# Expert weights laid out in memory as the half experts stand in SBUF

### What does this kernel compute?

```python
def _expert_choice_ffn(xn, router_w, w_gate, w_up, w_down):
    B, T, D = xn.shape
    cap = EC_CAPACITY * T // N_EXPERTS
    probs = jax.nn.softmax(jnp.einsum('btd,de->bte', xn, router_w).astype(jnp.float32), axis=-1)
    gate, idx = lax.top_k(jnp.swapaxes(probs, 1, 2), cap)
    bidx = jnp.arange(B)[:, None, None]
    xg = xn[bidx, idx]
    h = jax.nn.silu(jnp.einsum('becd,edf->becf', xg, w_gate)) * jnp.einsum('becd,edf->becf', xg, w_up)
    y = jnp.einsum('becf,efd->becd', h, w_down) * gate[..., None].astype(xn.dtype)
    return jnp.zeros_like(xn).at[bidx, idx].add(y)

def reference(x, ...):          # DEPTH = 1
    h = x
    h = h + _hybrid_mixer(_rmsnorm(h, norm_mix_w[0]), w_in[0], conv_w[0], ..., w_out[0])
    h = h + _expert_choice_ffn(_rmsnorm(h, norm_ffn_w[0]), router_w[0],
                               expert_w_gate[0], expert_w_up[0], expert_w_down[0])
    return _rmsnorm(h, norm_final_w)
```

### Which lines change?

The host lays the three weight tensors out anew: for each half expert, `wgu` holds per partition the 16384 values of gate and up in the order of the buffer WGU, and `wdn` the 8192 values of WDN. The loads and the copies to `pre_gu` and `pre_dn` then move one contiguous run per partition (64 KB of f32 for gate and up, 32 KB for down), where before they moved rows of 1024 values (4 KB of f32). Gate and up of a half are now one transfer instead of two. Values, types, buffers, waits and the number of bytes are unchanged.

```diff
--- before.py
+++ after.py
@@ -98,9 +98,8 @@
     psc_d = din("pool_scT", [128, 4])
     wout_d = din("w_out", [D, D])
     rw_d = din("router_wP", [128, 128])
-    wg_d = din("wg", [E, D, FF])
-    wu_d = din("wu", [E, D, FF])
-    wd_d = din("wd", [E, FF, D])
+    wgu_d = din("wgu", [2 * E, 128, 16384])
+    wdn_d = din("wdn", [2 * E, 128, 8192])
     cst_d = {n: din("c_" + n, [128, 128]) for n in CONST_NAMES}
     iota_d = din("c_iota", [128, 256])
     tok_d = din("c_tok", [128, 32])
@@ -111,8 +110,8 @@
 
     xn_d = nc.dram_tensor("xn_rows", [T, D], BF16).ap()
     h_d = nc.dram_tensor("h_rows", [T, D], F32).ap()
-    pre_gu = nc.dram_tensor("pre_gu", [max(1, len(PRE)), 128, 2, 8, 1024], BF16).ap()
-    pre_dn = nc.dram_tensor("pre_dn", [max(1, len(PRE)), 128, 8, 1024], BF16).ap()
+    pre_gu = nc.dram_tensor("pre_gu", [max(1, len(PRE)), 128, 16384], BF16).ap()
+    pre_dn = nc.dram_tensor("pre_dn", [max(1, len(PRE)), 128, 8192], BF16).ap()
 
     es = ExitStack()
     with es:
@@ -1598,36 +1597,23 @@
                 e.wait_ge(S["du_ak" + c.d], 5 * t)
             e.tensor_tensor(out=c.EMS[:, :, :], in0=c.EM[:, :, :], in1=c.st[:, :].unsqueeze(1).to_broadcast([128, 4, 128]), op=ALU.mult).then_inc(S["du_ems" + c.d], 1)
 
-        def src_gu(u, gu):
-            w = wg_d if gu == 0 else wu_d
-            return w[u // 2].rearrange("(c p) f -> p c f", p=128)[:, :, (u % 2) * 1024:(u % 2 + 1) * 1024]
-
-        def src_dn(u):
-            return wd_d[u // 2, (u % 2) * 1024:(u % 2 + 1) * 1024, :].rearrange("(c p) d -> p c d", p=128)
-
         def pool_pre(e, j):
 
             u = PRE[j]
-            for gu in range(2):
-                e.dma_start(out=pre_gu[j, :, gu, :, :], in_=src_gu(u, gu)).then_inc(S["pre_done"], 16)
-            e.dma_start(out=pre_dn[j, :, :, :], in_=src_dn(u)).then_inc(S["pre_done"], 16)
+            e.dma_start(out=pre_gu[j], in_=wgu_d[u]).then_inc(S["pre_done"], 32)
+            e.dma_start(out=pre_dn[j], in_=wdn_d[u]).then_inc(S["pre_done"], 16)
 
         def load_gu(e, u):
             if u >= 3:
                 e.wait_ge(S["e_h"], 8 * (u - 3) + 8)
-            if u in PRE:
-                e.dma_start(out=WGU[u % 3][:, :, :, :].rearrange("p g c f -> p (g c f)"), in_=pre_gu[PRE.index(u)].rearrange("p g c f -> p (g c f)")).then_inc(WGU_IN[u % 3], 32)
-            else:
-                for gu in range(2):
-                    e.dma_start(out=WGU[u % 3][:, gu, :, :], in_=src_gu(u, gu)).then_inc(WGU_IN[u % 3], 16)
+            src = pre_gu[PRE.index(u)] if u in PRE else wgu_d[u]
+            e.dma_start(out=WGU[u % 3][:, :, :, :].rearrange("p g c f -> p (g c f)"), in_=src).then_inc(WGU_IN[u % 3], 32)
 
         def load_dn(e, u):
             if u >= 3:
                 e.wait_ge(S["e_dn"], 8 * (u - 3) + 8)
-            if u in PRE:
-                e.dma_start(out=WDN[u % 3][:, :, :].rearrange("p c d -> p (c d)"), in_=pre_dn[PRE.index(u)].rearrange("p c d -> p (c d)")).then_inc(WDN_IN[u % 3], 16)
-            else:
-                e.dma_start(out=WDN[u % 3][:, :, :], in_=src_dn(u)).then_inc(WDN_IN[u % 3], 16)
+            src = pre_dn[PRE.index(u)] if u in PRE else wdn_d[u]
+            e.dma_start(out=WDN[u % 3][:, :, :].rearrange("p c d -> p (c d)"), in_=src).then_inc(WDN_IN[u % 3], 16)
 
         def pool_stage3(e):
             pool_copies(e, ("o", 0))
@@ -1826,6 +1812,11 @@
     c = host_consts()
     f = lambda a: np.ascontiguousarray(np.asarray(a, dtype=np.float32))
     x = f(inputs["x"])
+
+    wgu = np.empty((E, 2, 128, 2, 8, 1024), np.float32)
+    for gu, name in enumerate(("expert_w_gate", "expert_w_up")):
+        wgu[:, :, :, gu] = f(inputs[name][0]).reshape(E, 8, 128, 2, 1024).transpose(0, 3, 2, 1, 4)
+    wdn = np.ascontiguousarray(f(inputs["expert_w_down"][0]).reshape(E, 2, 8, 128, 1024).transpose(0, 1, 3, 2, 4))
     shared = {
         "w_in": f(inputs["w_in"][0]),
         "conv_wP": f(np.asarray(inputs["conv_w"][0]).T.reshape(12, 128, 5).transpose(1, 0, 2).reshape(128, 60)),
@@ -1839,9 +1830,8 @@
         "pool_scT": f(np.asarray(inputs["pool_scale"][0]).reshape(4, 128).T),
         "w_out": f(inputs["w_out"][0]),
         "router_wP": f(np.asarray(inputs["router_w"][0]).reshape(8, 128, 16).transpose(1, 0, 2).reshape(128, 128)),
-        "wg": f(inputs["expert_w_gate"][0]),
-        "wu": f(inputs["expert_w_up"][0]),
-        "wd": f(inputs["expert_w_down"][0]),
+        "wgu": wgu.reshape(2 * E, 128, 16384),
+        "wdn": wdn.reshape(2 * E, 128, 8192),
         "c_iota": c["iota"],
         "c_tok": c["tok"],
         "c_invc": c["invc"],
```

### What does the profiler show before the change?

The page is one execution under the profiler, slowest core; times in us unless marked ns, Lnnn a source line. Parts: engine busy times, 40 slices in busy tenths (PEclk is TensorE's granted clock), DMA queues, the critical chain, the costliest instruction groups (busy, mean ns, idle before and its releaser), DMA issues.

```text
span 2239.5 us, 40612 instructions; the slowest of 8 cores (2195.8 to 2239.5 us)
## 1 busy us (share of the span) xinstructions
PE 1551.6 (69%) x15377; PEld 1120.2 (50%) x15377; DVE 866.3 (39%) x1839; ACT 644.9 (29%) x1291; POOL 463.8 (21%) x440
## 2 busy tenths in 40 slices
PE   1666876977878886884498757565856757758662
PEld 1322435867667675553376545444644545545441
DVE  2699663756565666435422202110211202111014
ACT  4567652433433433331121101010111101111004
POOL 1244013343244352111011101110111101111000
PEclk9988898989998997976699988787978988788886
DMA  8999999077576565998579999999999999999998
GB/s 195 116 104 116 106 107 100 3 81 91 60 88 77 67 72 84 241 247 155 100 192 161 226 167 219 178 216 176 214 189 206 223 170 220 226 167 223 171 168 322
DMA packets 134925, 349.38 MB, mean 156 GB/s; under 512 B 6736, under 2 KB 13776, under 8 KB 132176
## 3 DMA queue, kind: packets, MB, share of 16 engines
q0 software_dynamic: 117600, 297.97, 82.7%
q1 hardware_dynamic: 17136, 48.81, 6.6%
HBM read 517.85 MB, written 100.66 MB: 276 GB/s over the span
## 4 chain that ended last, share of the span: by engine, by line
PE 50%; another core or an unknown queue 15%; DVE 9%; issue 8%; DMA 8%; ACT 6%; SPq 2%; POOL 1%; DVEq 0%; ACTq 0%; POOLq 0%
PE ps L757 17%; PE ps L737 9%; PE ps L586 6%; DMA h_rows<-arena,idx 4%; DVE arena L1116 3%; PE ps L592 3%; PE ps L368 2%; PE ps L547 2%; DMA h_rows<-arena 1%; DMA xn_rows<-arena 1%; PE ps L422 1%; PE ps L659 1%; DMA arena<-h_rows 1%; PE ps L724 1%
## 5 line engine op out<-in xcount | busy, mean ns | idle before, releaser
L757 PE MATMUL ps<-arena 128*128 128x256 bf16 x4096 | 546.3, 293 | 295.8 <-DVE arena L1412 175.9
L757 PEld LDWEIGHTS ps<-arena 128*128 128x128 bf16 x4096 | 424.3, 105 | 419.9 <-issue 316.3
L1412 DVE TENSOR_TENSOR arena<-arena,ps 128x256 bf16<-128x256 f32 x256 | 107.4, 420 | 638.6 <-ACT arena L1036 638.6
L737 PE MATMUL ps<-arena 128*128 128x512 bf16 x1024 | 272.6, 395 | 33.4 <-DMA arena<-wd 29.3
L1036 ACT ACTIVATE arena<-ps 128x256 f32<-128x256 f32 x256 | 96.6, 385 | 601.8 <-PE ps L757 601.8
L586 PE MATMUL ps<-arena 64*64 64x128 f32 (+1 forms) x2560 | 165.2, 270 | 24.7 <-issue 18.8
L368 PE MATMUL ps<-arena 128*128 128x512 bf16 x512 | 138.1, 430 | 58.3 <-ACT arena L811 34.5
L737 PEld LDWEIGHTS ps<-arena 128*128 128x128 bf16 x1024 | 103.5, 102 | 117.8 <-issue 47.9
L586 PEld LDWEIGHTS ps<-arena 64*64 64x64 f32 x2560 | 134.3, 146 | 40.9 <-issue 36.8
L1116 DVE SCALAR_TENSOR_TENSOR arena<-arena,cw 128x2048 f32<-128x2048 f32 x48 | 135.9, 2831 | 9.4 <-ACT arena L813 4.8
L1431 DVE TENSOR_SCALAR arena<-ps,gate 128x512 f32<-128x512 f32 x32 | 22.5, 746 | 283.3 <-DMA h_rows<-arena,idx 281.6
(11 more groups left out here) (247 smaller groups left out, 2270.6 us busy)
## 6 DMA issues: line engine op xcount, KB each, us to landing
arena<-wg POOLq DMA_DIRECT2D x22, 2048.0 KB, 60.0
arena<-wu POOLq DMA_DIRECT2D x22, 2048.0 KB, 72.1
arena<-wd POOLq DMA_DIRECT2D x22, 2048.0 KB, 78.8
arena<-pre_gu POOLq DMA_DIRECT2D x10, 4096.0 KB, 77.2
pre_gu<-wg POOLq DMA_DIRECT2D x10, 2048.0 KB, 25.0
pre_gu<-wu POOLq DMA_DIRECT2D x10, 2048.0 KB, 43.6
pre_dn<-wd POOLq DMA_DIRECT2D x10, 2048.0 KB, 61.3
arena<-pre_dn POOLq DMA_DIRECT2D x10, 2048.0 KB, 70.4
```

The costliest lines, as they stand in the source:

```text
L737: op = e.matmul(pf(jc * 2 + half), HTT[:, fc, jc * 128:(jc + 1) * 128], WDN[u % 3][:, fc % 8, half * 512:(half + 1) * 512], start=(fc == 0 ...
L757: op = e.matmul(pf(hb)[:, gu * 256:(gu + 1) * 256], WGU[u % 3][:, gu, dc, (fc % 8) * 128:(fc % 8 + 1) * 128], XG[e_ % 2][:, dc, :], start= ...
L1412: e.tensor_tensor(out=HTT[:, fc, :], in0=SGs[fc % 2][:, :], in1=pf(4 + fc % 2)[:, 256:512], op=ALU.mult).then_inc(S["e_ht"], 1)
```

### What were the times without the change?

| | |
|---|---|
| time, median of 3 runs | 2221.37 us (2219.77 to 2228.61) |
| span of the profiled execution (slowest core) | 2239.5 us (cores from 2195.8) |
| TensorE busy | 1551.6 us, 69% |
| VectorE, ScalarE, GpSimd busy | 866.3, 644.9, 463.8 us |
| GpSimd's DMA queue | 117600 packets, 297.97 MB, 82.7% of 16 engines' span |
| hardware DMA queue | 17136 packets, 48.81 MB, 6.6% |
| HBM read, written | 517.85 MB, 100.66 MB |

### Did it help?

Slower: a run takes 0.97% more time than it did.

The changed kernel took 2244.78 us (median of 4 runs, 2238.14 to 2257.18) against 2221.66 us before (2219.77 to 2228.61): ratio 1.0097, 95% interval 1.0058 to 1.0136, so 13 to 30 us slower. The forecast was 2220 us and no change.

The account below looks back on a forecast made before the run. The prediction took the expert stage to be bound by the rate of weight transfers, near 326 GB/s read. It summed 2221 - 6 (better rate) + 5 (longer waits for stores) = 2220 us, range 2170 to 2262 us.

Parts of the forecast that it names:

- That the experts are bound by weight transfers: Expert stage, 1400 to 1600 us: DMA share 1.05, TensorE works 131.19 of 200 us, waits 118.5 us for wu, 29.3 for wd.
- That long descriptors move no more bytes per second, with 6 us put in for a slightly better rate: Direct expert loads: 277 MB stay near 326 GB/s, 850 us; 341 GB/s would save 38 us, 313 would lose 35.
- That the copies ahead of the experts are off the path, so nothing was put into the sum for them: Ten half experts copied ahead of the expert stage: claimed off the path, with no term in the sum.
- That long descriptors may take a larger part from the small transfers of the output stage, 0 to 25 us: Between scans and experts: if engines alternate by descriptor, first halves' loads delay small transfers 0 to 25 us; 5 us summed.
- The sum: Whole kernel: 2221 - 6 (slightly better rate) + 5 (longer waits for the stores) = 2220 us.
- That nothing is lost by one transfer for gate and up: Expert stage: TensorE's first product of a half waits for gate and up together anyway, so one transfer loses nothing.

### Why was the prediction wrong?

**The outcome and its cause.** The forecast was 2220 us and no change; the kernel took 2244.78 us against 2221.66 us, ratio 1.0097 (1.0058 to 1.0136), inside the range of 2170 to 2262 us but on the slower side. The main cause is that transfers of one 64 KB run per partition, made beside other work, hold up that work: the ten copies made during the mixer lengthen it by 14 us, and the first two loads of gate and up weights lengthen the output stage (from the first load of x behind the mixer to the last store of h_rows) by 17 us. The expert stage gave back 13 to 19 us, less than was lost. With the copies alone returned to reads of 4 KB the mixer ended at 877.4 us instead of 890.8 (876.9 before), and the time was 2223.27 us, ratio 0.999. With the two loads also in their old form and order the output stage went from 139.8 to 120.9 us (122.1 before), and the time was 0.9897 of before (0.9844 to 0.995, on a second chip). The other way round, the kernel before with only these two loads changed had its output stage grow to 139.3 us. These two loads changed in length, in order and from two transfers to one together, so for them the form is shown as the cause and not the length alone; for the copies the new order stayed, and each transfer was made as two of short reads.

**That the experts are bound by weight transfers: right.** The DMA share there was 1.05 before and 1.01 after, and TensorE waited 147.8 us for weights before, 133.3 us after.

**That long descriptors move no more bytes per second, with 6 us put in for a slightly better rate: the size was off.** The step took the copied halves, which had long runs already, as the ceiling (313 GB/s written, against 326 GB/s read by the 4 KB reads). The rate rose by 2%: the windows of 200 us from 1200 to 2000 us write 199 GB/s on average before and 203 after. From trace to trace the expert stage shrank by 31.0 us, but the traced execution of before was a long one. From the timed runs: with only the copies returned to 4 KB reads the cores averaged 2204.8 us in 8 runs, the kernel before 2202.6 us in 18 runs on the same chip. As that kernel's output stage was 17.7 us longer, its other stages gained about 2.2 - 17.7 = -15.5 us. With the copies and the first two loads both in 4 KB reads of the new order it was 2207.6 us in 8 runs, with an output stage 17.9 us longer: about 13 us. With the copies in 4 KB reads and the two loads exactly as before, 2200.5 against 2219.3 us on the second chip, about 19 us. An estimate of the gain is thus 13 to 19 us, where 6 had been put; it takes each output stage from one trace.

**That the copies ahead of the experts are off the path, so nothing was put into the sum for them: wrong, and the step that failed.** Nothing waits for the copies until the experts. But others share the engines with them: 13.9 us were lost, 13.4 of them came back with the copies in 4 KB reads. In the scans (350 to 850 us) the only other DMA traffic is that of instructions. The largest group of TensorE's gaps without a visible reason from 350 to 880 us, core 4, before and after:

```profile
PE ps L586 <- issue: 18.8, 12, 3.3
```

```profile
PE ps L585 <- issue: 29.3, 9, 6.2
```

Averaged over the cores, from 350 to 850 us, such gaps of TensorE come to 62.1 us before (longest 4.8) and 72.3 us after (longest 8.5), which would fit instruction blocks that arrive late. But with the copies in 4 KB reads they were 66.5 us with a longest of 10.3, though the mixer had recovered. So the form of the copies is shown to be the cause; that it acts through the instruction fetch is not. The Trainium skill, Runtime: NRT & Kernel Launch, Instruction fetch mechanics, says that each sequencer refills its instructions in blocks of 16 KiB over a DMA queue of its own; the page of before has an instruction queue with 128 packets and 2.10 MB, 16.4 KB each, which agrees, and a second one with 61 packets and 0.50 MB, 8.2 KB each. No run here shows which sequencer waited for a block.

**That long descriptors may take a larger part from the small transfers of the output stage, 0 to 25 us: right in kind, but put into the sum with 5 us.** It measured 16.8 us. Before, the weights and the small transfers shared the engines (x loads 22.8 us to landing, h_rows stores 22.3 us, on core 4). After, the first eight x loads landed up to 67.0 us after their issue, the chain held 30.35 us for x and VectorE another 22.1 us, SyncE was held 26.09 us on one issue, and then the h_rows stores took 3.2 us. On core 4 GpSimd cast the fifth of the 16 tiles 46.7 us after the stage's first load before the change and 79.1 us after it; the eleven tiles behind it took 83.0 us before and 69.0 us after, near the 6.07 us that the arithmetic of one takes. So the stall cost 32.4 us, and the undisturbed rest gave 14.0 us back. The Trainium skill, DMA: Bandwidth & Descriptors, Queues, rings and completion order, states that an engine goes round between queues and changes over only at the end of a packet. By that rule longer packets would hold up the other queue for longer; the traces agree, with 26336 packets instead of 117600 for the same bytes and the stall reproduced by two transfers, though no run shows one engine serving one packet.

**The sum.** 2221.7 + 13.9 + 16.8 - (13 to 19) gives 2233 to 2239 us against 2244.8 measured, whose interval reaches down to a loss of 13 us. Some 5 to 11 us more aren't placed.

**That nothing is lost by one transfer for gate and up: not contradicted in the expert stage, and not tested alone.** TensorE's waits for gate and up at their first product were 118.5 us before and 98.8 us after.

### What carries over to other kernels?

Where a stage is bound by bulk transfers, long runs help little once rows of 4 KB already keep the DMA engines full (2% here); where bulk transfers run beside small ones that the arithmetic waits for, they can cost more (17 us for two loads, 14 us for ten copies). So choose the form of a transfer by its neighbours: here the loads during the experts were left long while the copies and the first two loads of gate and up went back to rows of 4 KB, and that version was 1.0% faster than before (ratio 0.9897, 0.9844 to 0.995). "Nobody waits for it" does not put a transfer off the path; ask also who shares the engines with it.

### What did the runs show of the hardware that was not expected?

- Reads of 4 KB out of rows laid one run per partition were slower than 4 KB reads out of the old matrices: experts 1068.7 against 1027.5 us, and gate and up of the first halves landed after 87.6 us on one core, against 33.6 and 56.3 us for the first three halves on another core before. Each transfer was cut in two at the same time. The Trainium skill, DMA: Bandwidth & Descriptors, Latency and other measured facts, reports copies between HBM tensors at 207 GB/s with partitions 512 KiB apart and down to 103 GB/s at 4 MiB, and calls the reason an inference. The partitions here lie much closer, 64 KB apart for gate and up after the change and 8 KB before; no run here padded them, so this stays open.
- What bulk loads cost a stage of small transfers beside them is not set by their bytes: the same 16.8 MB of reads cost the output stage 17 us more in one form than in the other.
- The traced execution of a kernel can be off by as much as the effect: the cores of the kernel before averaged 2220.7 us in the trace and 2202.6 us in 18 runs on one chip, and its median was 2224.17 us on one chip and 2242.82 us on another. Stages that agree over several kernels' traces are the firmer ground: the mixer took 875.5 to 878.1 us in five of the six kernels with short copies and 871.7 us in the sixth, and 890.8 and 892.5 us in the two with long ones.
